# A decoder step with gathered experts: second branch's products by tile, other gate order, other gather buffers and tail

## The chip, the cores and the metric

The kernel runs on one core of one Trainium2 chip. The metric is the device time of the whole program in microseconds (us); lower is better. The core has TensorE (PE, matrix products; PEld is its weight load), VectorE (DVE), ScalarE (ACT), GpSimd (Pool) and SyncE (SP). SP, ACT and Pool can issue DMAs, which move data between the device's main memory and the on-chip buffers. Each engine runs its own instructions in order and waits for others by semaphores.

## What is computed

One inference step of a one-layer decoder, all in float32, for 256 prompt tokens and 32 sample tokens (8 sequences of 4):

```
h  = rms_norm(x) ; z = h @ w_in          # queries, keys, values, gates, low-rank decay
ya = sliding-window attention with sinks ; yb = gated linear attention
m  = sigmoid(gate_a) * (ya @ w_branch_a) + sigmoid(gate_b) * (yb @ w_branch_b)
x  = x + m @ w_out
h2 = rms_norm(x)
q  = h2 @ w_q ; s = q . sub_keys         # 8 heads, two halves of 128 keys
16 best of each half -> 16 best sums -> 16 experts per token and head, softmax weights
x  = x + sum over experts of weight * gelu(u[e] . h2) * v[e]
y  = rms_norm(x)
```

There are 16384 experts; a row of u and the row of v with the same number lie side by side, 2048 float32 numbers (8 KiB). Each token needs 128 of them. Keys, values and states are outputs as well.

## The kernel before

**Tiles.** The tokens are three tiles: A and B, 128 prompt tokens each, and C, the 32 sample tokens. The program has two phases. Up to about 220 us it does the attention side; then it runs the experts.

**The expert phase.** It has 9 units of 32 gathers: unit 0 is tile C, units 1 to 4 are tile A (two heads each), 5 to 8 tile B. A gather is one indirect DMA, issued by Pool (L641), which brings 128 expert rows, 1 MiB, into one buffer. Then DVE takes the products with u (`dot`, L2000), ACT makes gelu and the weight (`weigh`, L1411 to L1422), and TensorE multiplies the v half by a weight matrix (`combine`, L1106) into sums that stay in PSUM. All four engines loop over the gather number q from 0 to 287. Before `dot`, TensorE spreads the token rows over the partitions (`spread_rows`, L1083).

**Buffers.** `slot_of` says which buffer gather q takes. A gather waits until the combine of the last gather in the same buffer is done. There are 4 buffers for q < EARLY (16), 6 from there to WIDER (40), then 10. Buffers become free only when what lay there has been used: gather 2 and 3 lie where the weights of gates 0 to 3 were (Pool waits for `gr3`); two buffers lie where the branch inputs and second gates were (Pool waits at EARLY for the last second-branch product `zb7`, and one gather later for the merges); the last four wait at WIDER for tile B's output product `wB3`.

**Work between gathers.** The list WORK holds the rest of the attention side and all routing as jobs: (name, engine that drains the PSUM bank, q at which TensorE does it, q at which it is drained, bank). TensorE does the jobs of step q right after combine q, DVE and ACT drain them at their own step. The jobs are: `za0..7`, `zb0..7` (the two branches' products, one of 8 column blocks each, for tiles A and B together; DVE multiplies by the gates and adds, L1822 to L1827), `wA0..3` and `wB0..3` (output product by quarters of columns, in two pieces each), `tA` (transposes of A's rows), `pq` (queries of a unit), `ps` (scores), `la1`, `lb1` (lists of unit 1's two heads), `list2..8`, `fq` (the mean square of finished rows). Routing itself, the search for the 16 best, is DVE work cut into steps, some of which stand at each q: unit 1's first head from q = 22 in 4 groups, its second from 30 in 13, unit 2 from 43, and unit n from 60 + 30 (n - 3) with a step at every second q. Gather 32 needs `la1`, gather 48 `lb1`, gather 64 `list2`, gather 96 `list3`.

**Weights.** SP loads the weights unit by unit (UNITS); each waits until the product that used its place is filled. The two halves of w_out for tiles A and B are `wo0b`, which waits for the second gate `gr7`, and `wo1b`, which waits for `za7`. `wA0` and `wA1` need the first, `wA2` and `wA3` the second.

**Second gates.** TensorE computes gates in the order SECOND_GATES: 4 to 7, then 0 to 3; the first of them early, five before the first list, two after it.

**Tail.** FINALS are the finished row groups: after the gathers that FULL_AT names, DVE adds the sums (L2052), ACT squares (L1466), TensorE adds over partitions (L1172), ACT takes the root (L1206; the root needs another function table than gelu), DVE scales (L2060), and SP sends four DMAs (L561). The last group is two quarters of tile B's rows. For it ACT loads the root table after the squares (L1210).

**Start.** SP sends four small DMAs with gain vectors (L506) and then the token rows (L507).

Of the kernel before, what the change touches and what calls it, by code (L numbers as in the profile page):

```python
# [11 lines left out]
ALU = mybir.AluOpType  # L12
ACT = mybir.ActivationFunctionType
# [93 lines left out]
SECOND_GATES = (4, 5, 6, 7, 0, 1, 2, 3)  # L107
# [49 lines left out]
SUM_BANK = {C: 4, A: 6, B: 4}  # L157
NB = 10
EARLY, WIDER = 16, 40
# [13 lines left out]
def pick_of(q):  # L173
# [5 lines left out]
    if q // GROUPS == 1:  # L179
# [10 lines left out]
              tuple((step,) for step in range(13)))  # L190
ROUTE_FROM = (22, 30, 43)
# [3 lines left out]
QUARTER_AT = (15, 16, 18, 20)  # L195
# [12 lines left out]
FINALS = [(C, (0,)), (A, (0, 1, 2, 3)), (B, (0, 1)), (B, (2, 3))]  # L208
FULL_AT = [GROUPS, 5 * GROUPS, NQ - 16, NQ]
# [19 lines left out]
MERGES = [f"z{_s}{_m}" for _s in "ab" for _m in range(KT)]  # L229
MERGE_AT = (-1, -1, 0, 1, 2, 3, 3, 4, 5, 6, 7, 7, 8, 9, 10, 10)  # L230
for _i, _z in enumerate(MERGES):
    WORK += [(_z, "v", MERGE_AT[_i], MERGE_AT[_i] + 2, (5, 6, 7, 2)[_i % 4])]
WORK += [("wA0", "v", 13, 14, 5), ("wA1", "v", 14, 15, 6), ("wA2", "v", 16, 17, 7), ("wA3", "v", 18, 19, 5),
         ("tA0", "a", 15, 16, 2), ("tA1", "a", 16, 17, 2), ("tA2", "a", 18, 19, 6), ("tA3", "a", 19, 20, 2),
         ("pq1", "a", 20, 21, 3), ("ps1", "a", 21, 21, 7), ("la1", "v", 25, 25, 2), ("lb1", "v", 42, 42, 5)]
for _i, _b in enumerate((6, 7, 6, 7)):
    WORK += [(f"wB{_i}", "v", 24 + 2 * _i, 25 + 2 * _i, _b)]
WORK += [("hB0", "a", 57, 57, 5), ("hB1", "a", 58, 58, 4), ("pq2", "a", 33, 34, 5), ("ps2", "a", 37, 38, 5),
         ("fq0", "a", 36, 37, 4)]
for _n in range(2, N_UNITS):  # L240
    _q, _l = route_at(_n), list_at(_n)
    if _n > 2:
        WORK += [(f"pq{_n}", "a", _q - 8, _q - 7, 5 if _q < 160 else 7), (f"ps{_n}", "a", _q - 4, _q - 3, 4 if _q < 160 else 6)]
    WORK += [(f"list{_n}", "v", _l, _l + 1, 5 if _l < 156 else 7)]
WORK += [(f"fq{_i}", "a", FULL_AT[_i] + 4, FULL_AT[_i] + 5, 6) for _i in range(1, 3)] + [("fq3", "a", NQ, NQ, 6)]
# [6 lines left out]
def pieces_of(job, last):  # L252

    if job == "pq1":
        return 16, 18, 19, 20
    if job == "wA1":
        return last, last
    return (last - 1, last) if job[0] == "w" else (last,)
# [15 lines left out]
def hybrid_step(nc, x_prompt, x_sample, cache_k, cache_v, state_gla, meta_tokens, g_mix, w_in, w_gate_up, b_gate,  # L274
                sinks, g_gla, w_a, w_b, w_out, g_ffn, w_pq, sub_keys, peer_uv, g_final, cst_in,
                y_prompt, y_sample, nk_prompt, nv_prompt, ns_prompt, nk_sample, nv_sample, ns_sample):
    with ExitStack() as ctx:
# [224 lines left out]
        def _(sp):  # L502
            for dst, src in ((gvec[0:8, :], g_mix[0].rearrange("(k p) -> k p", p=P)),
                             (gvec[8:16, :], g_ffn[0].rearrange("(k p) -> k p", p=P)),
                             (gvec[16:18, :], b_gate[0].rearrange("(k p) -> k p", p=P)), (gvec[18:19, :], g_gla)):
                sp.dma_start(dst, src).then_inc(gains_landed, 16)  # L506
# [48 lines left out]
            for i, (t, parts) in enumerate(FINALS):  # L555
# [3 lines left out]
                for c in range(4):  # L559
# [9 lines left out]
        def _(pool):  # L569
# [41 lines left out]
            def gather(q):  # L611
# [15 lines left out]
                if q == EARLY:  # L627

                    pool.wait_ge(work_filled, WORK_AT["zb7"] + 1)
# [19 lines left out]
        def _(pe):  # L649
# [368 lines left out]
            def head_queries(bank, n):  # L1018
# [8 lines left out]
                for hh in range(2):  # L1027
                    c0 = (h0 + hh) % 4 * P
                    for k in range(KT):
                        ins = pe.matmul(bank[:, hh * P:hh * P + P], w[:, k, c0:c0 + P], hT[:, k, COL[t]:COL[t] + P],  # L1030
                                        start=(k == 0), stop=(k == KT - 1))
# [59 lines left out]
            def combine(q):  # L1091
# [5 lines left out]
                opens = TILE_OF.index(t) == u and w == 0 and g % (16 if t == C else 8) == 0  # L1097
# [6 lines left out]
                bank, c0 = SUM_BANK[t] + part // 2, part % 2 * 256  # L1104
# [4 lines left out]
                ins.then_inc(combined, 1)  # L1109

# [28 lines left out]
            def work(job, part):  # L1139
# [9 lines left out]
                elif job.startswith("zb"):  # L1149
# [977 lines left out]
```

## Time and profile before

| | |
|---|---|
| median of three runs | 979.88 us (978.13, 979.88, 982.6) |
| the profiled execution | 982.51 us, span 980.7 us |
| PE busy | 737.1 us (75%), granted clock 0.753 |
| DVE busy | 591.6 us (60%) |
| ACT busy | 381.3 us (39%) |
| Pool | 297.1 us (30%) |
| chain that ended last | DMA 48%, PE 29%, issue 7%, DVE 7%, ACT 6% |
| gathers | 288, 20.2 us in the median from issue to landing |

The span is the time from the first to the last instruction of the profiled execution; its own time is 1.81 us longer, and it is compared with its own numbers here. The chain is followed back from the last instruction, each step to what released it. In a timeline row the columns are start, duration, engine, line, operation, output and inputs; in brackets stands how long the engine was idle before and what ended that. SPq marks DMA issues of SP. PEclk is the TensorE clock that was granted, 1.00 being 2.4 GHz and 0.50 being 1.2 GHz.

### The profile page before, as it was taken

How to read it: one execution, taken by the hardware profiler on the slowest of the kernel's cores; microseconds unless marked ns; L12 is line 12 of the kernel's file. 1: busy time of each engine (PE TensorE's matmuls, PEld its weight loads, DVE VectorE, ACT ScalarE, POOL GpSimd, SP SyncE). 2: the span in 40 equal slices, each digit the busy share in tenths (PEclk: the TensorE clock that was granted, in tenths of full speed). 3: DMA queues.
4: the chain of work that ended last, by engine and by line, in shares of the span. 5: the costliest groups of instructions: out<-in, count | busy, mean ns of one | idle time of the engine just before them, and what ended most of it. 6: DMA issues, size and time to landing. Idle time of an engine off the chain costs nothing.

```text
span 980.7 us, 13788 instructions
## 1 busy us (share of the span) xinstructions
PE 737.1 (75%) x4616; PEld 378.8 (39%) x4616; DVE 591.6 (60%) x1470; ACT 381.3 (39%) x1172; POOL 297.1 (30%) x317
## 2 busy tenths in 40 slices
PE   6999989989897877866856666666765766766664
PEld 5777767577564523312412212212311311211121
DVE  2122453474657788678487767777766766755453
ACT  2141532232235454446644334335334334333343
POOL 3100010203232443343253434333333333333320
PEclk9999999999998978665685755855855855555555
DMA  9932229638999999899999999999999999999993
GB/s 325 302 112 87 86 89 301 249 121 321 407 417 341 339 424 426 337 426 426 411 419 426 427 426 426 425 427 423 427 426 425 426 427 426 426 427 427 426 426 136
DMA packets 67613, 347.46 MB, mean 354 GB/s; under 512 B 8868, under 2 KB 14087, under 8 KB 30663
## 3 DMA queue, kind: packets, MB, share of 16 engines
q0 software_dynamic: 42352, 306.16, 75.4%
q1 hardware_dynamic: 25190, 40.42, 12.1%
q8 instruction: 38, 0.62, 0.2%
q14 instruction: 33, 0.26, 0.1%
HBM read 344.03 MB, written 3.54 MB: 354 GB/s over the span
## 4 chain that ended last, share of the span: by engine, by line
DMA 48%; PE 29%; issue 7%; DVE 7%; ACT 6%; POOL 1%; DVEq 0%; SPq 0%; POOLq 0%; ACTq 0%
DMA uv<-in_peer_uv,idx 48%; PE ps L680 10%; PE ps L1106 4%; DVE uv L2000 2%; PE ps L1118 2%; PE ps L1030 1%; PE ps L672 1%; ACT acts L1419 1%; ACT wz L1422 1%; PE ps L771 1%; POOL uv L641 1%; ACT h L1457 1%; ACT acts L1411 1%; PE ps L1083 1%; PE ps L790 1%
## 5 line engine op out<-in xcount | busy, mean ns | idle before, releaser
L2000 DVE CUSTOM_DVE_ANT_0 uv<-ps,uv 128x1024 f32<-128x1024 f32 x288 | 350.4, 1223 | 204.8 <-DMA uv<-in_peer_uv,idx 182.8
L1106 PE MATMUL ps<-uv,wz 128*32 128x256 f32 x2304 | 266.4, 549 | 205.4 <-ACT wz L1422 204.6
L641 POOL DMA_INDIRECT uv<-in_peer_uv,idx x288 | 274.5, 953 | 474.4 <-PE ps L1106 385.6
L1411 ACT ACTIVATE acts<-dots 128x1 f32<-128x1 f32 x288 | 58.2, 202 | 384.5 <-DVE dots L2000 381.7
L1106 PEld LDWEIGHTS ps<-uv,wz 128*32 128x32 f32 x2304 | 53.8, 129 | 385.5 <-ACT wz L1422 368.0
L680 PE MATMUL ps<-hT,ring 128*128 128x256 f32 (+2 forms) x512 | 123.0, 399 | 0.0
L680 PEld LDWEIGHTS ps<-hT,ring 128*128 128x128 f32 x512 | 96.3, 190 | 22.4 <-issue 1.0
L1422 ACT ACTIVATE wz<-cst,acts 128x32 f32<-128x32 f32 x288 | 92.5, 321 | 9.4
L1419 ACT ACTIVATE acts<-acts,wT 128x1 f32<-128x1 f32 x288 | 84.8, 295 | 9.3
L1083 PE MATMUL ps<-hla,e 128*128 128x512 f32 x160 | 77.3, 574 | 9.7 <-DVE dots L2000 8.2
L1083 PE MATMUL ps<-hlb,e 128*128 128x512 f32 x128 | 72.2, 662 | 0.0
L598 POOL TENSOR_TENSOR vblk<-vb,cst 32x1024 f32<-32x1024 f32 x4 | 7.6, 1907 | 152.2 <-PE ps L861 103.7
L1083 PEld LDWEIGHTS ps<-hla,e 128*128 128x128 f32 x160 | 31.7, 247 | 52.7 <-issue 28.4
L1083 PEld LDWEIGHTS ps<-hlb,e 128*128 128x128 f32 x128 | 29.8, 290 | 45.4 <-issue 39.7
L2000 DVE DVE_READ_ACCUMULATOR2_ANT dots<- 128x1 f32 x288 | 24.0, 83 | 0.0
L1411 ACT ACT_TABLE_LOAD x15 | 19.2, 1283 | 0.3
L1030 PEld LDWEIGHTS ps<-hT,ring 128*128 128x128 f32 x128 | 18.0, 229 | 3.2 <-issue 3.2
L1030 PE MATMUL ps<-hT,ring 128*128 128x128 f32 x128 | 18.8, 316 | 0.0
L1118 PE MATMUL ps<-ring,mT 128*128 128x256 f32 x64 | 17.4, 423 | 0.2 <-issue 0.2
L1118 PE MATMUL ps<-tslot,mT 128*128 128x256 f32 x64 | 15.9, 391 | 0.0
L790 PE MATMUL ps<-ybT,tslot 128*128 128x256 f32 x64 | 15.4, 389 | 0.0
L790 PE MATMUL ps<-yaT,tslot 128*128 128x256 f32 x64 | 15.3, 387 | 0.0
(340 smaller groups left out, 739.2 us busy)
## 6 DMA issues: line engine op xcount, KB each, us to landing
ring<-in_w_in SPq DMA_DIRECT2D x8, 2048.0 KB, 8.7
uv<-in_peer_uv,idx POOLq DMA_INDIRECT x288, 20.2
ring<-in_w_out SPq DMA_DIRECT2D x2, 2048.0 KB, 8.3
tslot<-in_w_out SPq DMA_DIRECT2D x2, 2048.0 KB, 19.0
tslot<-in_w_branch_a SPq DMA_DIRECT2D x2, 1024.0 KB, 10.4
tslot<-in_w_branch_b SPq DMA_DIRECT2D x1, 2048.0 KB, 17.3
tslot<-in_w_peer_q SPq DMA_DIRECT2D x1, 2048.0 KB, 8.4
ring<-in_w_peer_q SPq DMA_DIRECT2D x1, 2048.0 KB, 10.2
```

What stands on the lines that cost most here:

```text
L641: pool.indirect_dma_start(uv[s][:, :], None, peer_uv, bass.IndirectOffsetOnAxis(ap=idx[:, u, at:at + 1], axis=0)).then_inc(uv_landed[s], 16)
L672: ins = pe.matmul(bank[0:r, 0:n], hT[:, k, COL[t]:COL[t] + r], w[:, k, c0:c0 + n], start=(k == 0), stop=(k == KT - 1))
L680: ins = pe.matmul(bank[0:n, 0:width], w[:, k, c0:c0 + n], hT[:, k, 0:width], start=(k == 0), stop=(k == KT - 1))
L790: ins = pe.matmul(out, w[:, j, mt * P:mt * P + P], rows[:, j, 0:AB], start=(j == 0), stop=(j == 3))
L1030: ins = pe.matmul(bank[:, hh * P:hh * P + P], w[:, k, c0:c0 + P], hT[:, k, COL[t]:COL[t] + P], start=(k == 0), stop=(k == KT - 1))
L1083: ins = pe.matmul(ps[:, half_of(k) + n, :], e8[:, v, :], rows[:, cols], start=True, stop=True)
L1106: ins = pe.matmul(ps[32 * c:32 * c + 32, bank, c0:c0 + 256], wz[q % NS], uv[s][:, D + 256 * c:D + 256 * c + 256], start=opens, stop=True, ...
L1118: ins = pe.matmul(out[:, 0:256], mT[:, k, COL[t]:COL[t] + P], w[:, k, c0:c0 + 256], start=(k == 0), stop=(k == KT - 1))
L1411: act.activation(acts[:, 0, s:s + 1], dots[:, s:s + 1], ACT.Gelu).then_inc(gelu_done, 1)
L1419: act.activation(acts[:, 1, s:s + 1], acts[:, 0, s:s + 1], ACT.Copy, scale=wT[:, u, at:at + 1]).then_inc(factored, 1)
L1422: act.activation(wz[s], C_("slots")[:, 32 * (g % 4):32 * (g % 4) + 32], ACT.Copy, scale=acts[:, 1, s:s + 1]).then_inc(wz_ready, 1)
L2000: dve.tensor_tensor_reduce(u, rows, u, 1.0, 0.0, ALU.mult, ALU.add, dots[:, s:s + 1]).then_inc(dotted, 1)
```

## The change

- The second branch is done by tile: `yA0..3` and `yB0..3` instead of `zb0..7`, two column blocks of one tile per job (`branch_pair`, `merge_pair`). `yA` stand at q = 5 to 8, `yB` at 17 to 20. The output product of a tile waits only for that tile's merges.
- Tile A's jobs (`wA`, `tA`, `pq1`, `ps1`) stand three gathers earlier, ACT's squares of A's quarters too, and go to another buffer; unit 1's first routing begins at 19, its second head's takes 8 gathers from 30, unit 2's begins at 38; `la1`, `lb1` stand at 22 and 37, `list2` at 52.
- EARLY is 28 and WIDER 34.
- Second gates run in the order 0 to 7.
- The query job `pq` of each unit is done in two pieces at neighbouring steps; some PSUM banks are exchanged.
- The last final group is split in two, one quarter each; ACT loads the root table before the last squares; the last group's four output DMAs are issued by SP and ACT, two each.
- The four gain loads are issued by ACT.

```
-SECOND_GATES = (4, 5, 6, 7, 0, 1, 2, 3)
+SECOND_GATES = (0, 1, 2, 3, 4, 5, 6, 7)
-SUM_BANK = {C: 4, A: 6, B: 4}
+SUM_AT = {C: ((4, 0),) * 4, A: ((6, 0), (6, 256), (7, 0), (7, 256)), B: ((4, 0), (4, 256), (5, 0), (6, 0))}
-EARLY, WIDER = 16, 40
+EARLY, WIDER = 28, 34
-              tuple((step,) for step in range(13)))
-ROUTE_FROM = (22, 30, 43)
+              ((0, 1), (2, 3), (4, 5), (6, 7), (8, 9), (10,), (11,), (12,)))
+ROUTE_FROM = (19, 30, 38)
-QUARTER_AT = (15, 16, 18, 20)
+QUARTER_AT = (12, 13, 15, 17)
-FINALS = [(C, (0,)), (A, (0, 1, 2, 3)), (B, (0, 1)), (B, (2, 3))]
-FULL_AT = [GROUPS, 5 * GROUPS, NQ - 16, NQ]
+FINALS = [(C, (0,)), (A, (0, 1, 2, 3)), (B, (0, 1)), (B, (2,)), (B, (3,))]
+FULL_AT = [GROUPS, 5 * GROUPS, NQ - 16, NQ - 8, NQ]
-MERGE_AT = (-1, -1, 0, 1, 2, 3, 3, 4, 5, 6, 7, 7, 8, 9, 10, 10)
+MERGE_AT = (-1, -1, 0, 1, 2, 3, 3, 4)
+for _i, (_at, _drain) in enumerate(((5, 7), (6, 8), (7, 9), (8, 9))):
+    WORK += [(f"yA{_i}", "v", _at, _drain, (5, 6, 7, 2)[_i])]
+for _i, (_at, _drain) in enumerate(((17, 19), (18, 20), (19, 21), (20, 22))):
+    WORK += [(f"yB{_i}", "v", _at, _drain, (5, 6, 2, 7)[_i])]
-WORK += [("wA0", "v", 13, 14, 5), ("wA1", "v", 14, 15, 6), ("wA2", "v", 16, 17, 7), ("wA3", "v", 18, 19, 5),
+WORK += [("wA0", "v", 10, 11, 5), ("wA1", "v", 11, 12, 6), ("wA2", "v", 13, 14, 7), ("wA3", "v", 15, 16, 5),
...
-    WORK += [(f"wB{_i}", "v", 24 + 2 * _i, 25 + 2 * _i, _b)]
+    WORK += [(f"wB{_i}", "v", 23 + 2 * _i, (25, 27, 29, 31)[_i], _b)]
...
-                    pool.wait_ge(work_filled, WORK_AT["zb7"] + 1)
+                    pool.wait_ge(work_filled, WORK_AT["yB3"] + 1)
...
+            def branch_pair(out, unit, n, rows, t):
+                for i in range(2):
+                    c0 = (2 * n + i) * P
+                    for j in range(4):
+                        ins = pe.matmul(out[:, i * P:i * P + P], w[:, j, c0:c0 + P], rows[:, j, COL[t]:COL[t] + P],
...
-                    pe.wait_ge(merged, KT)
+                    pe.wait_ge(merged, 4 * "AB".index(job[1]) + 2 * part + 2)
...
+            load_sqrt()
+            final_squares(4)
+            final_root(4)
+            act.wait_ge(y_ready, len(FINALS))
+            for c in range(2, 4):
+                act.dma_start(y_prompt[0, 224:256, cols], xq[B][lanes, 3, :]).then_inc(y_out[len(FINALS) - 1], 16)
```

## Rows read from the trace of the kernel before

**Rows 1.** The page's GB/s line: 40 equal slices of the span.
```profile
GB/s 325 302 112 87 86 89 301 249 121 321 407 417 341 339 424 426 337 426 426 411 419 426 427 426 426 425 427 423 427 426 425 426 427 426 426 427 427 426 426 136
```

**Rows 2.** Timeline of the first 6 us; columns: start us, us, engine, line, operation.
```profile
0.75 0.40 SPq L506 DMA_DIRECT2D gvec<-in_g_norm_mix  x1
...
2.12 0.37 SPq L507 DMA_DIRECT2D x<-in_x_prompt  x1
...
5.74 1.06 ACT L1217 ACTIVATE mT<-x 128x1024 f32<-128x1024 f32 x1 [3.50 <-DMA x<-in_x_prompt]
```

**Rows 3.** Timeline of Pool: gather 2.
```profile
227.08 0.94 POOL L641 DMA_INDIRECT uv<-in_peer_uv,idx  x1 [4.32 <-PE ps L680]
```

**Rows 4.** DMA issues (us to landing), the gathers' landing times, and SP's timeline.
```profile
ring<-in_w_out SPq DMA_DIRECT2D x1, 2048.0 KB, 7.6
...
tslot<-in_w_out SPq DMA_DIRECT2D x1, 2048.0 KB, 26.0
...
DMA to landing us min/median/max: 5.6/20.2/22.6
...
245.46 0.37 SPq L521 DMA_DIRECT2D tslot<-in_w_out  x1
```

**Rows 5.** Timeline of PE, and one stretch with PEclk, DMA share and GB/s.
```profile
243.44 1.99 PE L790 MATMUL ps<-yaT,tslot 128*128 128x256 f32 x8
...
268.48 0.64 PE L1106 MATMUL ps<-uv,wz 128*32 128x256 f32 x8 [1.41 <-ACT wz L1422]
...
285.10 1.06 PE L1042 MATMUL ps<-hT,tslot 128*128 128x128 f32 x8
...
299.21 0.64 PE L1106 MATMUL ps<-uv,wz 128*32 128x256 f32 x8 [1.46 <-ACT wz L1422]
...
303.69 3.78 PE L1118 MATMUL ps<-ring,mT 128*128 128x256 f32 x8
...
462.91 6.31 PE L1030 MATMUL ps<-hT,ring 128*128 128x128 f32 x32
...
300.00:310.00 10.00, 8.47 (x34) 4.87 (x34) 9.66 (x30) 7.37 (x12) 2.82 (x3) 0.66 0.95 377
```

**Rows 6.** Timeline of DVE: a merge, unit 1's routing and list, dots 43, 57, 71, list 2.
```profile
249.33 0.42 DVE L1823 TENSOR_TENSOR sgb<-ps,sgb 128x256 f32<-128x256 f32 x1
...
298.42 0.49 DVE L1859 MAX8 sv<-sc 128x8 f32<-128x128 f32 x2 [3.08 <-ACT sc L1450]
...
312.39 0.17 DVE L1989 CAST idx<-ps 128x16 int32<-128x16 f32 x1 [0.77 <-PE ps L1014]
...
358.30 1.22 DVE L2000 CUSTOM_DVE_ANT_0 uv<-ps,uv 128x1024 f32<-128x1024 f32 x1 [0.15 <-DVE wT L1990]
...
395.96 1.22 DVE L2000 CUSTOM_DVE_ANT_0 uv<-ps,uv 128x1024 f32<-128x1024 f32 x1
...
404.13 0.19 DVE L1973 CAST idx<-ps 128x32 int32<-128x32 f32 x1 [5.80 <-PE ps L1006]
...
429.20 1.23 DVE L2000 CUSTOM_DVE_ANT_0 uv<-ps,uv 128x1024 f32<-128x1024 f32 x1 [0.52 <-DMA uv<-in_peer_uv,idx]
```

**Rows 7.** Timeline of Pool: gathers 48, 64 and 96.
```profile
358.90 0.94 POOL L641 DMA_INDIRECT uv<-in_peer_uv,idx  x1 [11.47 <-DVE idx L1989]
...
405.16 0.95 POOL L641 DMA_INDIRECT uv<-in_peer_uv,idx  x1 [16.73 <-DVE idx L1973]
...
484.80 0.94 POOL L641 DMA_INDIRECT uv<-in_peer_uv,idx  x1 [7.26 <-DVE idx L1973]
```

**Rows 8.** Timeline of the tail: the last weighing, the last final group, SP's last DMAs.
```profile
970.61 0.20 ACT L1411 ACTIVATE acts<-dots 128x1 f32<-128x1 f32 x1 [1.58 <-DVE dots L2000]
...
972.70 0.69 DVE L2052 TENSOR_TENSOR h<-h,ps 128x512 f32<-128x512 f32 x1 [2.12 <-PE ps L1106]
...
974.34 1.28 ACT L1210 ACT_TABLE_LOAD   x1
...
976.22 0.88 DVE L2060 SCALAR_TENSOR_TENSOR h<-h,fst,gfq 128x256 f32<-128x256 f32 x2
...
948.99 29.89 SPq L561 DMA_DIRECT2D out<-h  x8
```

## Prediction before the result was known

> **What bounds the kernel now.** I read the page's busy strip first, then the Pool engine's timeline, then each engine's timeline around the places where the strip dips. The strip's GB/s line [rows 1] is the main view: from the eleventh slice on, most slices stand at 424 to 427 GB/s. That is the 288 gathers of 1 MiB each, one every 2.456 us at that rate (1.0486 MB at 427 GB/s). A stage that stands lower has lost (427 - GB/s)/427 of its 24.5 us. So the kernel's time is a start of about 221 us until the first gather, 288 such spacings, the losses, and a tail. The losses are: slice 10, 6.1 us; slices 13 and 14 (294 to 343 us), 4.9 and 5.1 us; slice 17 (392 to 417 us), 5.2 us; slices 20 and 21, 0.9 and 0.5 us. The Pool timeline says what the queue waited for. At gather 2 it waits 4.32 us for the last branch gate [rows 3]; at gather 48 it waits 11.47 us and at gather 64 16.73 us for a routing list, and at gather 96 7.26 us for the next list [rows 7]. After 417 us only gather 96's wait leaves a mark, so everything before is worth what it does to the moment from which the gathers never pause again. Dot 71 is released by its gather at 429.20 us [rows 6]; seven spacings back, gather 64 sits on that line at 429.20 - 7 x 2.456 = 412.0 us. Anything that moves this 412.0 moves the end.
>
> **Part 1: start.** Four small loads of gain vectors leave SP's queue for ACT's. SP begins the first of them at 0.75 us and the first token rows at 2.12 us; ACT's first squares wait for those rows until 5.74 us [rows 2]. The rows now go out at 0.75, so rows, norm, transposes and all weight loads queued behind them on SP come 1.37 us earlier; from there to the first gather the chain is TensorE work and needs no other start. On ACT the four issues and a table load come before its first wait on the rows (1.3 + 1.28 us, done by 3.5, rows there by 4.4): hidden. If that cover failed, at most those 1.3 us would come back. I take -1.4; bounds -1.4 and 0.
>
> **Part 2: gate order.** With gates 0 to 7 in natural order, gate 3 is done before list 0, so gathers 2 and 3 start about 4 us sooner: the 4.32 us wait is gone. But the first half of the second w_out load now follows gate 7. It had landed in 7.6 us while no gather ran [rows 4]; now its 2 MB (two spacings, 4.9 us) share the gathers' transfers. A gain of 4 to 5 us and a cost of 4.9 us cancel: I take 0 at gather 12; bounds -4 and +5.
>
> **Part 3: the first tile's path.** Tile B's half of the second branch (four jobs) moves from before gather 11 to steps 17 to 20, and tile A's output quarters, transposes, queries and scores move three gathers earlier. A job of the branch over 256 columns takes 1.99 us on TensorE; the new job has twice as many products of 128 columns, of which eight take 1.06 us, so 2.1 us [rows 5]: eight of them cost 0.9 us more than before, which is inside the bounds here. Between combine 12 and the start of the first routing, TensorE has four output pieces less (4 x 1.99), two new branch jobs more (2 x 2.1) and three combines less (3 x 0.64): -5.7 us. Against it stands a wait that was not there: output quarter 2 needs the other w_out half, issued at 245.46 us and 26.0 us on its way beside the gathers [rows 4], so there at 271.5 us, while TensorE arrives at 268.48 + 0.64 = 269.1 us [rows 5]: +2.4 us. Behind the waiting product stand combine 13 and with it gather 17. Net, the first routing starts 3.3 us before 298.42 us [rows 6]. DVE then has three branch merges more inside the routing (each two operations of 0.42 us, 2.5 us in all), so list 1 comes at 312.39 - 3.3 + 2.5 = 311.6 us [rows 6]: hardly earlier, but at gather 22, not at gather 25.
>
> The trace has 26.0 us for that w_out half [rows 4]. The Trainium skill, "DMA: Bandwidth & Descriptors" (Queues, rings and completion order), says that each DMA engine takes turns between the queues that have work, a packet at a time. By even turns I estimate two times 4.9 us and a landing by 258 us, no wait, and a sum lower by 2.4 us; the 26.0 speaks against even turns here.
>
> **Part 4: four buffers to gather 28, ten from 34.** Two extra buffers came at gather 16 and the last four at 40; now at 28 and 34. The last four need tile B's output, eight pieces which all stand behind list 1 on TensorE: from 311.2 us, 8 x 1.99 + 7 x 0.64 + 0.8 (one broadcast) = 21.2 us, so 332.4; Pool issues gather 34 about 1 us later and it lands at the earliest 5.6 us after that [rows 4], at 339.0 us. From there ten buffers keep the stream full: gather 64 sits at 339.0 + 30 x 2.456 = 412.7 us, against 412.0. So the buffers and parts 2 and 3 together give +0.7 us: the losses of slices 13 and 14 stay, those of slice 17 are traded for a later start. What this rests on is that no list is late. The second half routing now takes 8 gathers and not 13, so gather 48's list is there about 352 us, when the queue is full to gather 47 until 370. Unit 2's routing took from dot 43 to dot 57, 358.30 to 395.96 us [rows 6]; started at dot 38 (about 354 us) it ends by 392, and the list is no longer held for the transposes of tile B (the 5.80 us wait at 404.13 us [rows 6]), so it is there by 395 against 406 when gather 64 must leave. Bounds of parts 3 and 4: -8 us (DVE and TensorE wait nowhere and gather 34 leaves at 325) and +14 us (rival 2).
>
> **Part 5: gather 96.** The query product of the next unit, one block of 6.31 us on TensorE at 462.91 us [rows 5], is split in two over two steps, with combines between. The list behind it should come about 2 us sooner; slices 20 and 21 can give back 1.4 us. I take -1.4; bounds -1.8 and 0.
>
> **Part 6: tail.** The last final step now covers one quarter, not two: the add of 0.69 us becomes 0.42, one square of about 0.5 us goes, and the root table of 1.28 us and its first use no longer stand behind the squares but beside the last combine, so that the root waits only for the squares' sum: these three together bring it about 1.2 us forward [rows 8]. One scaling of 0.44 us of the 0.88 goes; and of four output issues in a row, from 977.10 to 948.99 + 29.89 = 978.88 us, SP and ACT do two each (-0.85) [rows 8]. The sum is -2.5 us. The extra quarter before it costs two table loads and a root, 2.8 us, on ACT between products 285 and 286, where ACT idles 1.58 us per gather [rows 8]: 286 is 1.2 us late, 287 just in time. If that cover is missed, 1.3 us come back. Bounds -3.5 and 0.
>
> A table load takes 1.28 us in the trace [rows 8]. The Trainium skill, "ScalarE: Activation LUTs" (Rules for kernel authors), budgets about 2.7 us for a switch. By that the extra pair would make product 287 late by an estimated 2.5 us and the tail's gain would be gone; 1.28 is measured, and it decides.
>
> **Sum.** -1.4 + 0 + 0.7 - 1.4 - 2.5 = -4.6 us on the profiled execution's 982.51 us (span 980.7), which stands 2.63 us above the median of 979.88: 975.3 us in terms of the median. About 0.5% (4.9 us) is what a measurement here tells from no change.
>
> **Rivals.**
> 1. *More gain.* Four buffers don't bind, w_out comes early enough, and DVE hides the merges: gather 34 leaves at 327 rather than 333.4 us, 6.4 us more: 968.9 us. For it: in slices 13 and 14 it is DVE and TensorE, not transfers, that are late. Against it: four buffers leave four spacings, 9.8 us, for a buffer's whole round, and of these the transfer alone takes 5.6 at the least [rows 4].
> 2. *Slower: TensorE's clock in tile B's output.* In the first routing TensorE has nothing but combines, one gather long without any job. In the trace the granted clock from 300 to 310 us was 0.66, a stretch partly at 1.2 and partly at 2.4 GHz, after TensorE had waited for ACT's weights before its combines, and one output piece took 3.78 us and not 1.99 [rows 5]. All eight pieces now stand behind that lull and gate the last buffers. A piece at the low level costs about 1.8 us more; three undo the sum, six make it slower (+6.2), all eight give 975.3 + 14.3 = 989.6 us. Against it: the clock was back at 1.00 from 310 us on. The Trainium skill, "TensorE: Matmul & The Clock Gate" (Why this matters for your kernels), warns of idle gaps between bursts; the row agrees.
> 3. *The lists stay late.* DVE doesn't keep up from gather 30 to 52 and gather 64 still runs the queue dry for slice 17's 5.2 us: 980.5 us, no change. For it: dots, both routings and the row split make DVE the busiest engine there. Against: 11 us of margin.
>
> **How the numbers follow.** Forecast 0.42, with its own range 971 to 979; rival 1 0.22, rival 2 0.18, rival 3 0.18. The threshold for faster, 975.0, cuts the forecast nearly in half: faster 0.20 + 0.22 = 0.42; the rest of the forecast and rival 3 make 0.22 + 0.18 = 0.40 for no change; slower 0.18. The range, 965 to 986 us, takes in rival 1 with part 2's bound of -4, and rival 2 up to about six slow pieces (975.3 + 10.8).
>
> **What would show it.** First squares at 4.4 us; gather 2 right behind gather 1; a TensorE wait for w_out before output quarter 2 near 270 us; list 1 near 310; gather 34 near 332, then no wait of Pool at gathers 48 and 64 for a list; dot 71 near 428.5; from the last add to the end 5.5 us where it was 8.0 [rows 8]. I am wrong if gather 34 leaves before 328 or after 338 us, if slice 17 still dips, or if the last table load stands behind the squares.

## The result, and the profile after

The changed kernel takes 986.1 us in the median of 17 runs (984.8 to 990.8), the kernel before 981.5 us in 17 runs beside them. The ratio is 1.0055 with a 95% interval of 1.0044 to 1.0066: 5.4 us slower (4.6 by the medians). The prediction said 4.6 us faster. The profiled execution took 984.98 us, its span 982.8 us, 2.1 us more than before. It lies 1.1 us below its kernel's median, and the profiled execution of the kernel before 1.0 us above its own, so the two traces show less than half of the loss; the sizes of the costs are taken from the runs further down.

The GB/s line of the changed kernel's page, in slices of 24.57 us, answers to [rows 1]:

```profile
GB/s 338 306 93 91 81 102 309 238 23 403 421 316 211 399 425 426 426 398 425 426 427 426 427 425 425 426 426 425 425 427 426 427 427 425 427 426 426 425 428 184
```

Slices 8 to 11 together carry nearly what they carried before (1085 against 1098). Slices 12 to 14 stand at 316, 211 and 399: (3 x 427 - 926)/427 x 24.57 = 20.4 us lost, where [rows 1] lost 10.6. Slice 17 has no dip any more (5.2 us back), slice 18 has a new one (1.7 us), slices 20 and 21 have none (1.4 us back). Net the stream loses 9.9 - 5.2 + 1.7 - 1.4 = 5.0 us; the tail gives 2.7 back. That makes 2.3 us, close to the span's 2.1.

Within slices 12 to 14 the timelines show the stops. First PE, around the wait for w_out, the first combine behind the routing, and tile B's first and last output piece:

```profile
271.81 3.57 PE L1127 MATMUL ps<-tslot,mT 128*128 128x256 f32 x8 [2.41 <-DMA tslot<-in_w_out]
275.30 0.64 PE L1104 MATMUL ps<-uv,wz 128*32 128x256 f32 x8
...
309.71 1.08 PE L1104 MATMUL ps<-uv,wz 128*32 128x256 f32 x8 [5.81 <-ACT wz L1438]
...
311.60 3.76 PE L1127 MATMUL ps<-ring,mT 128*128 128x256 f32 x8
...
331.81 1.99 PE L1127 MATMUL ps<-tslot,mT 128*128 128x256 f32 x8
```

DVE: the routing's first step, dots 20 and 22, list 1, then dots 30 and 80:

```profile
295.44 0.49 DVE L1882 MAX8 sv<-sc 128x8 f32<-128x128 f32 x2 [4.19 <-ACT sc L1466]
...
297.28 1.21 DVE L2023 CUSTOM_DVE_ANT_0 uv<-ps,uv 128x1024 f32<-128x1024 f32 x1
...
307.51 1.23 DVE L2023 CUSTOM_DVE_ANT_0 uv<-ps,uv 128x1024 f32<-128x1024 f32 x1
...
311.80 0.17 DVE L2012 CAST idx<-ps 128x16 int32<-128x16 f32 x1 [1.19 <-PE ps L1013]
...
331.10 1.23 DVE L2023 CUSTOM_DVE_ANT_0 uv<-ps,uv 128x1024 f32<-128x1024 f32 x1 [0.92 <-DMA uv<-in_peer_uv,idx]
...
458.57 1.23 DVE L2023 CUSTOM_DVE_ANT_0 uv<-ps,uv 128x1024 f32<-128x1024 f32 x1 [1.25 <-DMA uv<-in_peer_uv,idx]
```

Pool: gathers 17, 26, 27 and 34; and three stretches of all engines (as in [rows 5], the last three columns are PEclk, DMA share and GB/s): output quarter 2, tile B's first output piece, and the ten microseconds around it:

```profile
276.78 0.94 POOL L640 DMA_INDIRECT uv<-in_peer_uv,idx  x1 [5.97 <-PE ps L1104]
...
311.63 0.94 POOL L640 DMA_INDIRECT uv<-in_peer_uv,idx  x1 [5.93 <-PE ps L1104]
317.59 0.94 POOL L640 DMA_INDIRECT uv<-in_peer_uv,idx  x1 [5.02 <-PE ps L1104]
...
334.62 1.02 POOL L640 DMA_INDIRECT uv<-in_peer_uv,idx  x1 [6.11 <-PE ps L1127]
```
```profile
271.80:275.40 3.60, 3.59 (x12) 2.59 (x16) 1.23 (x2) 0.90 (x4) 0.00 (x0) 0.55 1.01 424
...
311.60:315.30 3.70, 3.70 (x10) 2.98 (x11) 1.49 (x4) 0.82 (x3) 0.94 (x1) 0.50 0.56 177
...
310.00:320.00 10.00, 10.00 (x50) 6.55 (x43) 5.72 (x13) 2.46 (x9) 2.83 (x3) 0.70 0.40 123
```

Read together: output quarter 2 waits 2.41 us for w_out and then runs at a granted clock of 0.55, nearly all of it at 1.2 GHz (3.57 us, not 1.99); combine 13 stands behind it, and gather 17 behind combine 13. From 295 us the routing on DVE holds dots 20 to 22, so ACT's weights and combine 22 come only at 309.71; with four buffers Pool then waits for a combine at each gather, and from 310 to 320 us the stream stands at 123 GB/s. In the kernel before, list 1 came at nearly the same time (312.39 us, [rows 6]), but by then 31 gathers had been sent, the last of them at

```profile
309.00 0.94 POOL L641 DMA_INDIRECT uv<-in_peer_uv,idx  x1 [3.46 <-PE ps L1106]
```

In the changed kernel 27 had, the last (gather 26) at 311.63 us.

The tail: the last table load, the last add, and ACT's output issues, where [rows 8] has the old order:

```profile
976.27 1.28 ACT L1224 ACT_TABLE_LOAD   x1
...
977.46 0.42 DVE L2079 TENSOR_TENSOR h<-h,ps 128x256 f32<-128x256 f32 x1 [2.12 <-PE ps L1104]
...
980.16 0.86 ACTq L1520 DMA_DIRECT2D out<-h  x2
```

From the last add to the end of the span it is now 982.8 - 977.46 = 5.3 us, forecast 5.5, before 8.0.

### The profile page after: what moved, and what is told of

Its sections match the earlier page's. It is cut to its first block, busy times and chain, and to the rows that moved or that the text cites. A ratio compares the mean times of both kernels' runs of the same rounds, so it can differ in the third digit from the quotient of the medians.

```text
span 982.8 us, 13938 instructions
## 1 busy us (share of the span) xinstructions
PE 744.9 (76%) x4682; PEld 389.5 (40%) x4682; DVE 590.9 (60%) x1472; ACT 384.2 (39%) x1175; POOL 297.9 (30%) x317
## 4 chain that ended last, share of the span: by engine, by line
DMA 43%; PE 32%; DVE 10%; issue 8%; ACT 6%; POOL 0%; DVEq 0%; POOLq 0%; ACTq 0%
DMA uv<-in_peer_uv,idx 40%; PE ps L679 10%; PE ps L1104 5%; DMA tslot<-in_w_out 3%; PE ps L1028 3%; DVE uv L2023 2%; PE ps L1081 2%; PE ps L1127 1%; PE ps L671 1%; ACT acts L1435 1%; PE ps L770 1%; ACT wz L1438 1%; ACT acts L1427 1%; ACT L1427 1%; PE ps L1054 1%
## 5 line engine op out<-in xcount | busy, mean ns | idle before, releaser
L679 PEld LDWEIGHTS ps<-hT,ring 128*128 128x128 f32 x512 | 96.1, 190 | 22.6 <-issue 1.0
L1081 PE MATMUL ps<-hla,e 128*128 128x512 f32 x160 | 79.6, 589 | 10.3 <-DVE dots L2023 9.3
L1028 PE MATMUL ps<-hT,ring 128*128 128x128 f32 x128 | 22.0, 343 | 0.0
L1028 PEld LDWEIGHTS ps<-hT,ring 128*128 128x128 f32 x128 | 20.2, 248 | 4.3 <-issue 4.3
L1116 PE MATMUL ps<-ybT,tslot 128*128 128x128 f32 x128 | 16.4, 281 | 0.0
L1116 PEld LDWEIGHTS ps<-ybT,tslot 128*128 128x128 f32 x128 | 14.9, 191 | 3.3 <-issue 2.9
## 6 DMA issues: line engine op xcount, KB each, us to landing
tslot<-in_w_branch_a SPq DMA_DIRECT2D x2, 1024.0 KB, 10.6
```

The source lines that it names most:

```text
L679: ins = pe.matmul(bank[0:n, 0:width], w[:, k, c0:c0 + n], hT[:, k, 0:width], start=(k == 0), stop=(k == KT - 1))
L1081: ins = pe.matmul(ps[:, half_of(k) + n, :], e8[:, v, :], rows[:, cols], start=True, stop=True)
L1116: ins = pe.matmul(out[:, i * P:i * P + P], w[:, j, c0:c0 + P], rows[:, j, COL[t]:COL[t] + P], start=(j == 0), stop=(j == 3))
```

## The experiments

Times are medians; a ratio is to the kernel before on the same chip, with its 95% interval. "Back" is the difference of a ratio from the changed kernel's 1.0055; by the two intervals such a difference is uncertain by 1.5 to 2.7 us either way. Four theories were tested on parts 3 and 4: the four buffers (1), the late half of w_out (2), computation from dot 34 to 70 that runs behind its landings (3), gather 34 as the point that sets the line, that is, the moment from which one gather lands every 2.456 us (4).

**Buffers at 26.**
```
-EARLY, WIDER = 28, 34
+EARLY, WIDER = 26, 34        # and the order of the buffers that follows from it
```


> The changed kernel with one edit: the two extra buffers are taken up at gather 26 and not at 28 (26 takes the one that tile B's branch inputs free, 27 the gates', then 2, 3, 0, 1). Theory 1, four buffers: from 270 to 320 us the queue stops each time a combine is late, because no buffer is left; gathers 26 to 28 can leave at about 306, 310 and 311 us where they left at 311.6, 317.6 and 318.8, the slice that stood at 211 GB/s comes to 300 or more, and 4 to 6 us come back: 980 to 982 us against 986. Theory 2, the late second half of w_out: nothing changes before 300 us and the late chain behind it stays: within 1.5 us of the changed kernel. Theory 3, computation: dots 34 to 70 run behind their landings in any case, so gathers that come earlier only wait in more buffers and the gain is given back between 400 and 440 us: within 1.5 us of the changed kernel, with slices 14 to 17 below 420 GB/s.

984.6 us, ratio 1.0029 (1.0016 to 1.0042): 2.6 us back, between theory 1 and the others. Gathers 26 to 28 left at 305.93, 310.26 and 311.55 as expected, and slice 13 rose to 305. But the next slice fell:

```profile
GB/s 337 307 94 94 79 105 309 237 22 401 420 309 305 321 424 426 427 387 425 427 426 427 426 426 426 427 427 423 426 426 427 426 427 426 426 427 426 425 428 194
```

Of the 5.4 us won in slice 13, 4.5 were lost again in slice 14 (321 where it was 399): gather 34 left at 334.36, as late as in the changed kernel. Buffers alone move the hole.

**Four buffers to 28 in the kernel before.**
```
-EARLY, WIDER = 16, 40
+EARLY, WIDER = 28, 40
```


> The kernel before with one edit: the two extra buffers at gather 28 and not at 16 (the last four stay at 40). Theory 1: the same stops as in the changed kernel, 5 to 10 us more lost in slices 12 to 14; the 5.2 us that gather 64's list cost before can hide part of it: 3 to 8 us slower than before. Theory 2: no late w_out here, so no loss: within 1 us. Theory 3: list 2 is late by its computation, which buffers don't move: within 2 us.

982.0 us, 1.0013 (0.9995 to 1.0030): at most 3 us, likeliest 1.3. Theory 1 as written falls: four buffers up to 28 are not what costs 10 us.

**Parts 1, 5 and 6 alone.** (The kernel before with the diffs of those parts.)

> The kernel before with parts 1, 5 and 6 alone (gain loads on ACT's queue, query product in two pieces, tail by one quarter); gate order, branch, buffers and routing as before. If these parts are worth what the changed kernel's trace shows of them (0.9 us at gather 0, 2.0 us between landings 80 and 100, 2.7 us behind the last dot), 5.6 us faster than before: about 976 us, and 10 us faster than the changed kernel, so that all of the loss is parts 2 to 4. If the start's gain is used up at gather 64's list and the split product was worth something only with the other routing, 2.7 us: 979.

978.2 us, 0.9956 (0.9939 to 0.9973): 4.3 us faster than before and about 9.8 faster than the changed kernel. The loss is in parts 2 to 4. The parts gave less than the trace's 5.6; why, the runs of single parts show.

**Old gate order in the changed kernel.**
```
-SECOND_GATES = (0, 1, 2, 3, 4, 5, 6, 7)
+SECOND_GATES = (4, 5, 6, 7, 0, 1, 2, 3)
```


> The changed kernel with the old order of the second gates (4 to 7, then 0 to 3). The first half of w_out's load still waits for the last gate, so gathers 2 and 3 again leave about 5 us later. Theory 2: with the gate order the w_out halves come as before or earlier and TensorE's wait of 2.4 us before output quarter 2 and the slow piece behind it (1.6 us) go: 2 to 4 us faster than the changed kernel. Theories 1 and 3: the wait moves, the stops between 300 and 320 us stay: within 1.5 us of the changed kernel.

984.2 us, 1.0019 (0.9997 to 1.0042), with runs from 979 to 991: inconclusive as a time. In its profile the wait did not go, it grew, and the clock behind it was low:

```profile
273.25 3.75 PE L1127 MATMUL ps<-tslot,mT 128*128 128x256 f32 x8 [3.65 <-DMA tslot<-in_w_out]
276.94 1.08 PE L1104 MATMUL ps<-uv,wz 128*32 128x256 f32 x8
```

So the old gate order doesn't bring the second half sooner. The granted clock was 0.50 from 273.2 to 278.0 us. The load leaves at 244.46 us here and takes 28.7 us; in the changed kernel it leaves at 244.97 and takes 26.7 us beside the gathers (that kernel's DMA issues from 240 to 275 us):

```profile
tslot<-in_w_out SPq DMA_DIRECT2D x1, 2048.0 KB, 26.7
```

**No wait for w_out.**
```
-                unit = f"wo{i // 2}b"
+                unit = "wo0b" if t == 0 else f"wo{i // 2}b"
```


> The changed kernel, with tile A's output quarters 2 and 3 multiplied by the first half of w_out instead of the second (so tile A's rows are other numbers; the amount of work is the same, and the second half is still loaded). The wait of 2.4 us for the second half before output quarter 2 and the slow piece behind it (3.57 us and not 1.99) are gone. Theory 2, the late half of w_out: gather 17 leaves at about 273 us and not at 276.8, the first routing begins at about 291.5 and not at 295.4, list 1 and gather 34 come 4 us earlier (330.6), and 3 to 5 us come back: 981 to 983 us. Theory 1, the buffers alone, and theory 3, computation from dot 34 to 70: the chain after 300 us stays, within 1.5 us of the changed kernel's 986.

981.8 us, 1.0008 (0.9995 to 1.0021): 4.6 us back (2.9 to 6.3). Theory 2 holds: the wait of 2.4 us, the slow piece behind it, and what queues there are together worth that much; tile A's rows pick other experts here, at the same full rate of the stream. Gather 34 leaves at 330.90. Theory 3 as the cause falls, since the computation behind dot 34 was left as it was; but it takes some back, as slice 18 dips deeper (381 GB/s, in the changed kernel 398).

**The last four buffers at 40.**
```
-EARLY, WIDER = 28, 34
+EARLY, WIDER = 28, 40
```


> The changed kernel with the last four buffers at gather 40 and not at 34. In the run with two buffers at 26 the stream won 5 us at 320 us and had lost it again by 340, where gather 34 stands for tile B's last output product. Theory 4, gather 34 sets the line: with six buffers it needs only combine 28 (329 us) and leaves at about 330 and not at 334.6, the dip between 330 and 340 us is smaller, 2 to 4 us come back: 982 to 984 us. Theory 3: dots 34 to 70 are late by their own work, the gathers wait for combines soon after: within 1.5 us of 986. If six buffers up to 40 are too few for the second head's routing, slower than the changed kernel by 1 to 3 us.

987.9 us, 1.0064 (1.0039 to 1.0088): nothing comes back that can be told. Gather 34 left at 333.38, 1.2 us earlier, and 2.7 us earlier counted from gather 0, which left at 220.96 in this execution and at 219.49 in the changed kernel's. But now gathers 35 to 39 each wait for a combine, up to 348.72, and the wait for w_out happened to be longer (3.08 us). Theory 4 as a matter of that one gather falls.

**Parts 1, 5, 6 and the later routing.** (Of part 3: 8 gathers for the second head, unit 2 from 38, lists at 37 and 52.)

> The kernel before with parts 1, 5 and 6, and of part 3 the later routing alone: the second head's routing in 8 gathers from 30, unit 2's from 38, lists at 37 and 52. Branch, gates, first routing (from 22) and buffers (16, 40) as before. If gather 64's late list cost the kernel before its 5.2 us, the dip in slice 17 goes and the time falls by 4 to 5 us against the run of parts 1, 5 and 6 (978.2): 973 to 974 us. Theory 3: the dots behind it are late in any case, the dip turns into waits for combines: 976 to 978.

976.0 us, 0.9954 (0.9938 to 0.9970), the lowest median of all. The dip of slice 17 is gone:

```profile
GB/s 338 304 102 87 87 90 299 249 126 333 386 420 350 307 406 428 424 427 426 427 426 426 427 426 427 424 428 423 426 426 427 425 428 426 427 426 426 427 425 158
```

Its median is 2.2 us below that of parts 1, 5 and 6; the ratios (0.9954 and 0.9956) don't tell the two apart. Whether the earlier list is worth time stays open.

**Natural gates alone, in the kernel before.**
```
-SECOND_GATES = (4, 5, 6, 7, 0, 1, 2, 3)
+SECOND_GATES = (0, 1, 2, 3, 4, 5, 6, 7)
```


> The kernel before with the natural gate order alone (part 2). Gathers 2 and 3 leave 4 to 5 us earlier and the first half of w_out is loaded beside the gathers. The prediction's step: gain and cost cancel, within 1 us of before. Theory 2: the first half, which now comes about 15 us later, makes the second half later too, and output quarter 2 (gather 16 here) waits: 1 to 4 us slower.

981.7 us, 1.0001 (0.9987 to 1.0016): part 2 is worth nothing, as forecast.

**Gain loads behind tile A's rows.** (The kernel with the later routing; SP sends A's rows, the four gains, then B's rows.)

> The kernel of parts 1, 5, 6 and the later routing (976.0 us), with the gain loads back on SP's queue, behind tile A's rows and ahead of tile B's. In the changed kernel the gains, sent by ACT beside the rows, landed only at 7.0 us (3.8 before), the copy of the gains stood ahead of the reciprocal on DVE, and the first transposes began at 8.60 us against 8.33: part 1 gave nothing there. Theory 5, the gains' landing eats part 1: here rows go out at 0.75 us, gains land near 6, the first transposes begin at about 7.3 us, and the time is 1 us lower, 975. Rival: from the first transposes on TensorE and the weight loads set the pace, and gather 0 comes at 219.4 or 220.8 us whatever the start: within 0.7 us of 976.

977.1 us, 0.9965 (0.9955 to 0.9976): no gain. With the constants there after 4.0 us the first transposes begin at 6.90 us, 1.4 earlier than before, but B's rows land later and ACT's second squares wait for them:

```profile
6.90 1.97 PE L692 MATMUL ps<-cst,hrow 128*128 128x128 f32 x8 [1.26 <-DVE hrow L1536]
8.23 1.06 ACT L1216 ACTIVATE mT<-x 128x1024 f32<-128x1024 f32 x1 [2.65 <-DMA x<-in_x_prompt]
```

Gather 0 came at 221.16 us, no earlier than anywhere else. Theory 5's gain of 1 us did not come; the rival, within 0.7 us of 976, is nearer. As B's rows were delayed, whether a start that is earlier in all its parts would reach gather 0 stays open.

**Part 1 alone.** (Its diff on the kernel before.)

> The kernel before with part 1 alone (gain loads on ACT's queue). The prediction's step: 1.4 us faster, 980.2 against 981.5. Theory 5: squares at 4.5 us as forecast, but first transposes near 8.6 us and gather 0 no earlier: within 0.5 us of before.

981.9 us, 1.0011 (0.9998 to 1.0025): nothing, as theory 5 (the late landing eats the gain) said; squares at 4.36 us, first transposes at 8.99.

**No wait for w_out and buffers at 26.** (Both edits above.)

> The changed kernel with both edits: tile A's output quarters 2 and 3 from the first half of w_out (other numbers in tile A's rows), and the two extra buffers at gather 26. Alone they gave back about 4.5 and 2 to 2.6 us. If they are two costs, they add: 979 to 980 us, and 1.5 to 2 us are left against the run of parts 1, 5 and 6 (978.2). If both are the same lateness seen twice (theory 3, what comes before dot 70 is bound by computation), no more than the first alone: 981.5 to 982.5.

980.7 us, 0.9995 (0.9985 to 1.0005): 5.9 us back. That is 1.3 us more than without the wait alone, and the intervals (1.6 us either way on the difference) don't tell it from nothing: whether the buffers are a second cost or the same one stays open.

**Part 5 alone.** (Its diff on the kernel before.)

> The kernel before with part 5 alone (query product in two pieces). The prediction's step: slices 20 and 21 give back 1.4 us, 980.1 against 981.5. Theory 6: the dip of slices 20 and 21 stood in one profiled execution of before; kernels with the old, unsplit product (extra buffers at 28, and natural gates alone) show 425 to 427 GB/s there: nothing comes back, within 0.5 us of before.

980.5 us, 0.9996 (0.9979 to 1.0013): the interval holds both nothing and the forecast 1.4 us. Theory 6, that the dip of slices 20 and 21 belongs to one execution of before, doesn't hold either. Five profiled executions have the old, unsplit product. In that of before (411 and 419), of part 1 alone (415 and 423) and of part 6 alone (412 and 420) the slices dip, in that with two buffers at 28 (426 and 426) and that with natural gates they don't. This is the line of part 6 alone, then that of natural gates alone:

```profile
GB/s 329 311 101 87 86 93 299 247 122 334 395 417 339 342 418 427 338 427 427 412 420 427 427 425 426 426 426 424 426 425 427 426 426 427 426 426 427 426 426 175
...
GB/s 327 308 107 90 84 97 305 243 30 387 423 424 343 352 421 427 344 427 427 425 427 427 426 426 427 426 427 423 427 427 426 426 428 425 427 427 426 426 425 135
```

In all 12 kernels with the split product both slices stand at 425 or more. Counted from gather 0, gather 96 left at 261.0 us with part 5 alone, at 264.0 to 264.5 in the three that dip, and at 264.5 and 261.7 in the two that don't. Whether the split brings that list sooner, and what it is worth in time, stays open.

**Part 6 alone.** (Its diff on the kernel before.)

> The kernel before with part 6 alone (tail by one quarter, root table ahead of the squares, output issues shared). Ten profiles show 11.3 us from the start of the last dot to the end with the old tail and 8.7 with the new. The prediction's step: -2.5; expected 2.7 us faster than before, and the same as parts 1, 5 and 6 together (ratio 0.9956, 4.3 us) within its interval, because part 1 alone and part 5 alone came out at nothing. Rival: parts 1 and 5 are worth something together with 6; then 1.5 us more than this run's.

978.7 us, 0.9965 (0.9953 to 0.9978): 3.4 us faster, within the intervals the whole of what parts 1, 5 and 6 bring.

**Tile B's branch early.**
```
-((17, 19), (18, 20), (19, 21), (20, 22))
+((12, 13), (13, 14), (15, 16), (16, 17))
-EARLY, WIDER = 28, 34
+EARLY, WIDER = 22, 34
```


> The changed kernel with tile B's branch at 12, 13, 15 and 16 instead of 17 to 20, drained a step later each, and the two extra buffers at gather 22. TensorE then has 4 x 2.1 us of work where it waited 2.4 us for w_out and ran a slow piece, the merges stand ahead of the first routing and not inside it, and six buffers are there when the routing holds the dots. If the late half of w_out, the four buffers and the merges inside the routing are all of what parts 3 and 4 cost: as the kernel with parts 1, 5, 6 and the later routing, 976 to 978 us, 8 to 10 us faster than the changed kernel. If something else in parts 3 and 4 costs as well (the first routing three gathers earlier, the last four buffers at 34): 980 to 982.

983.8 us, 1.0020 (1.0010 to 1.0030): a miss. The wait for w_out shrank to 0.43 us, there were six buffers from 22 and no merge stood in the routing, and yet only 3.4 us came back. Its GB/s line:

```profile
GB/s 336 306 96 86 86 96 301 245 31 381 415 285 352 306 424 427 427 425 425 427 426 427 428 426 425 426 426 424 426 426 426 426 428 426 427 426 427 425 427 169
```

Slice 12 fell to 285, and slices 12 to 14 together lost 19.5 us, in the changed kernel 20.4. I read it so: TensorE had the same work ahead of the first list and did it between gathers 10 and 18, and each gather had to wait for more of it (4.2 to 4.5 us at gathers 17, 18 and 20). List 1 was no earlier (312.29).

**First routing at 22.** (On the kernel without the w_out wait and with buffers at 26.)
```
-ROUTE_FROM = (19, 30, 38)
+ROUTE_FROM = (22, 30, 38)
-("la1", "v", 22, 22, 2)
+("la1", "v", 25, 25, 2)
```


> The kernel with no wait for w_out and the buffers at 26 (980.7 us; tile A's output quarters 2 and 3 are again made with the first half of w_out), and the first routing at 22 and list 1 at 25 as before, instead of 19 and 22. 2 to 4 us are still open between that kernel and the one with the tail alone. If they are the price of a routing that holds dots 20 to 22 and with them the gathers, 1 to 3 us come back: 978 to 980. If the routing's place costs nothing, list 1 comes 2 to 4 us later, tile B's output product and gather 34 with it: 981 to 984.

978.7 us, 0.9972 (0.9957 to 0.9986): 2.3 us back against that kernel (0.6 to 4.0). List 1 came 5.9 us later (315.31 against 309.42 us) and gather 34 still 3.2 us earlier (329.26 against 332.44). Three of tile B's eight output pieces now ran on TensorE while DVE was routing:

```profile
301.33 1.99 PE L1127 MATMUL ps<-ring,mT 128*128 128x256 f32 x8
...
305.70 1.99 PE L1127 MATMUL ps<-ring,mT 128*128 128x256 f32 x8
...
309.50 1.99 PE L1127 MATMUL ps<-ring,mT 128*128 128x256 f32 x8
...
314.37 0.90 PE L1013 MATMUL ps<-cst,lists 128*128 128x16 f32 x4
```

In the changed kernel all eight pieces stood behind the list, and TensorE idled 5.81 us ahead of combine 22. The edit does more than one thing: three branch merges of tile B, which stood inside the routing, are done before it here (the last at 300.78 us, the routing from 301.12), so the 2.3 us are not the price of the place alone.

**The account.** Part 6 alone is at 0.9965, the changed kernel at 1.0055: 0.9% or 8.8 us for the other parts. Taken away one after the other, the w_out wait gives 4.6, the buffers on top of it 1.3, and the early routing with three merges in it 2.3; 0.7 us is left, which the intervals don't tell from nothing. That the three together are the loss is shown to about 2 us; the single shares are uncertain by 1.6 to 1.7 us each and go by this order (buffers first, they are 2.6).

## Why the prediction was wrong, step by step

**The step that failed** is parts 3 and 4's "it lands at the earliest 5.6 us after that [rows 4], at 339.0 us. From there ten buffers keep the stream full: gather 64 sits at 339.0 + 30 x 2.456 = 412.7 us", and with it the +0.7. What led up to it came as forecast: wait for w_out at 269.4 to 271.8 us, first routing at 295.44 (forecast 295.1), list 1 at 311.80 (311.6), gather 34 at 334.62 (333.4). The line behind it did not: dot 80 is released by its landing at 458.57, which puts gather 64 at 458.57 - 16 x 2.456 = 419.3 us, 6.6 later.

The 5.6 is the landing time in an empty queue; when gather 34 was issued, this queue still held gathers that had been kept back until 318 us: dot 30 above is released by its landing only at 331.10. Four spacings behind that make 340.9 us for gather 34, not 339.0: 1.9 of the 6.6. The other 4.7 came after it: from 331.10 to 458.57 us 50 gathers landed, in 127.5 us instead of 122.8. The changed kernel's transfers of that stretch (packets and MB of all queues, then of the gathers' queue):

```profile
DMA packets 7488, 53.28 MB, mean 418 GB/s; under 512 B 877, under 2 KB 1005, under 8 KB 1005
...
q0 software_dynamic: 7287, 53.04, 100.1%
```

At 418 and not 427 GB/s the stretch lost 2.7 us. Other DMAs moved 0.24 MB, 0.6 us. And the gathers' queue moved 50.6 gathers' worth while 50 landed: 1.4 us of transfers for gathers that were still under way at the end. So "ten buffers keep the stream full" was nearly right, but the line does not begin at a first landing in an empty queue. Nor does gather 34 alone set it: from 321 us on the stream was all but full, so I read the stop before gather 27 (317.59 us) as what set it, with gather 34 close behind; the run with buffers at 26, which moves the first of the two and not the second, fits this.

The deeper error is that I priced parts 3 and 4 by milestones on TensorE and DVE, and took all before gather 34 as worth what it does to gather 34. The w_out wait was in the sum at 2.4 us, set against 5.7 us of TensorE work saved; the run without it gave back 4.6. Nor did the milestones say that list 1 at the same time but three gathers lower means fewer gathers sent by then (27 where it was 31): the run with the routing at 22 has a later list 1, an earlier gather 34 and a lower time. The prediction's signs of being wrong stayed silent: gather 34 was between 328 and 338, slice 17 had no dip, the table load stood ahead of the squares. Of what it listed to look for, only dot 71 was far off (near 428.5 forecast, 439.57).

**Part 1 (-1.4): wrong.** The squares began at 4.58 us (forecast 4.4), but TensorE's first product, the turning of the gains, needs the gains and 64 KB of constants that Pool loads, and waited for the constants until 7.05 us. The changed kernel, up to its first transposes:

```profile
7.05 0.29 PE L665 MATMUL ps<-cst,gvec 19*128 19x19 f32 x1 [7.05 <-DMA cst<-shape_constants]
...
7.38 0.18 DVE L1543 COPY gT<-ps 128x19 f32<-128x19 f32 x1 [6.50 <-PE ps L665]
7.59 0.16 DVE L1550 RECIPROCAL stat<-stat 128x1 f32<-128x1 f32 x1
...
8.60 1.75 PE L691 MATMUL ps<-cst,hrow 128*128 128x128 f32 x7 [1.26 <-DVE hrow L1551]
```

The kernel before did the two products at:

```profile
3.81 0.26 PE L666 MATMUL ps<-cst,gvec 19*128 19x19 f32 x1 [3.81 <-DMA gvec<-in_g_gla_norm]
...
8.33 1.75 PE L692 MATMUL ps<-cst,hrow 128*128 128x128 f32 x7 [4.26 <-DVE hrow L1532]
```

The constants' load itself was not touched. Its time to landing (DMA issues of the first 10 us), before and after:

```profile
cst<-shape_constants POOLq DMA_DIRECT2D x1, 64.0 KB, 2.3
```
```profile
cst<-shape_constants POOLq DMA_DIRECT2D x1, 64.0 KB, 5.7
```

Issued at 1.27 us in both, it had been ahead of the rows' transfers and was now among them. The copy of the turned gains stands ahead of the reciprocal in DVE's order, so the first transposes came no earlier (8.60 against 8.33 us) instead of 1.4 earlier. In the run of part 1 alone the same load took 5.5 us; there the profile names the gains as the last to land (7.47 us). The expectation above blamed the gains alone; which of the two ends the wait differs by run. I had counted what stands behind the rows on SP's queue, and not what the rows would now delay.

**Part 2 (0): right in the number**, shown by the run with the gates alone, but not for the reason given. Counted from gather 0, gathers 2 and 3 left 4.0 us earlier (2.63 against 6.64 us). But gather 4 waits for combine 0, before (first line, gather 0 at 220.44 us) as with the natural gates (second line, gather 0 at 219.25 us):

```profile
232.35 0.94 POOL L641 DMA_INDIRECT uv<-in_peer_uv,idx  x1 [3.08 <-PE ps L1106]
...
231.17 0.95 POOL L641 DMA_INDIRECT uv<-in_peer_uv,idx  x1 [7.09 <-PE ps L1106]
```

That is 11.9 us behind gather 0 in both: the gain was gone by gather 4. The load's cost was smaller, too: dots 5 to 8 came 0.6 to 1.9 us later, and gather 13 left 40.0 us behind gather 0 against 40.1. No gain and cost of 4 to 5 us cancelled; the 0 was luck.

**Part 5 (-1.4): open.** The dips stand in three of five profiled executions without the split and in none with it, and the time of part 5 alone holds both 0 and -1.4. Booked as a full 1.4 us, it was the reading of one execution.

**Part 6 (-2.5): right.** 2.7 us in the trace, 3.4 by its ratio. Product 286 came 1.3 us late behind the two table loads (forecast 1.2) and 287 in time.

**Rivals.** The first falls: gather 34 left at 334.6. The second came true in small: behind the 5.81 us without work the granted clock was 0.50, combine 22 took 1.08 us (0.64 at 2.4 GHz) and the first of tile B's eight pieces 3.76 (1.99). The other seven ran at 1.99, so it is not the loss that this rival meant; but combine 23 and gather 27 stood behind the slow ones, and no run tells what that cost by itself. The larger price of the low clock was behind the w_out wait. The third falls as told: no list held gather 64, and slice 17, its sign, is not where the loss is; the lateness that it names is left in slice 18 (1.7 us).

On the load of w_out I had the rule of the Trainium skill, "DMA: Bandwidth & Descriptors" (Queues, rings and completion order), by which the queues take turns a packet at a time, and set 26.0 us against it. The changed kernel's trace agrees with that rule; I had taken turns of packets for turns of bytes. From 245 to 270 us the gathers' queue (q0) and SP's (q1) moved (packets, MB, share):

```profile
q0 software_dynamic: 1101, 8.08, 76.9%
q1 hardware_dynamic: 1111, 2.40, 24.4%
```

The packets are even, but those of the gathers carry 7.3 KB each and those of SP's loads 2.2 KB. So SP's queue gets 23% of the bytes. At that share of 420 GB/s I estimate 22 us for the half's 2.1 MB, not the prediction's "by 258 us"; it took 26.7. The other 5 us, in which the wait of 2.4 us lies, are not explained: a load of 512 KB, issued 0.4 us behind it on the same queue, had its part in the turns, and no run is without it.

## What to carry to other kernels

When a stream passes under a block of work that takes the same time wherever it stands, moving the block to a lower loop index brings its end no sooner; fewer transfers are under way when it begins, and each stop needs buffers for its whole length. Price a wait by a run or a stage without it, not by setting it off against work saved elsewhere on the same engine. Before a dip is booked as a gain, see it in several executions; and when a large load is brought forward, ask which small loads it now delays, on every queue, and who waits for them.

## What the runs showed of the hardware that was not expected

- A load of 64 KB took 2.3 us when it went ahead of 1 MB of rows on another queue, and 5.7 us when the rows had left half a microsecond before it.
- TensorE came back from a wait of 2.41 us at a granted clock of 0.55 for one piece (3.57 us, not 1.99), and from 3.65 us at 0.50 for a piece and a combine (3.75 and 1.08 us, not 1.99 and 0.64). So these two waits cost 1.6 and 2.2 us more than their length; behind a wait of 0.43 us (tile B's branch early) the piece took 1.96 us.
- A load of 2 MB took 7.6 us while no gather ran [rows 4] and 26.0 to 28.7 us beside the gathers: the two queues moved equal numbers of packets, of 2.2 and 7.3 KB.
- Gather 0 came between 219.2 and 221.2 us in the profiles, with part 1 (219.2 to 221.0) as without it (219.3 to 220.7): an early gain of 1 us is not to be read from one profile.
